# Moving the SBUF buffers of a two-layer encoder kernel to multiples of 512 bytes

## The edit

A buffer `lead` of 96 floats (384 bytes) in each partition goes ahead of all others, and a buffer `gap` of 64 floats (256 bytes) between `blank` and `junk`. Neither is ever read or written. The constants are lengthened from 984 to 1024 floats in each partition (3936 to 4096 bytes), with the last 40 unused; their load grows by 160 bytes for each partition, and the views of the payload end where they did. By the sizes of the buffers, everything from `raw` to `cst`, which began 128 bytes past a multiple of 512, now begins at a multiple; `junk`, the attention buffers and the SwiGLU rows, which began 224 bytes past one, do too. `small` begins 256 bytes past one. No instruction is added or taken away.

```diff
--- before.py
+++ after.py
@@ -65,7 +65,9 @@
 C_SIN = C_COS + T * HD
 C_SLOT = C_SIN + T * HD
 C_ROW = C_SLOT + E
-C_ALL = C_ROW + T * TOP_K * 4
+C_END = C_ROW + T * TOP_K * 4
+C_ALL = 8 * P
+LEAD, GAP = 96, 64
 NOWHERE = 1e6
 
 
@@ -78,7 +80,7 @@
     c[:, C_ONES:C_ONES + P] = 1.0
     c[:, C_TRI:C_TRI + E * E] = np.tril(np.ones((E, E)), -1).reshape(1, -1)
     c[:, C_SLOT:C_SLOT + E] = SEQ * np.arange(E)
-    row = c[:, C_ROW:].reshape(P, T, TOP_K, 4)
+    row = c[:, C_ROW:C_END].reshape(P, T, TOP_K, 4)
     token = np.arange(T)[None, :] * P + np.arange(P)[:, None]
     for k in range(TOP_K):
         row[:, :, k, 0], row[:, :, k, 1] = token, TOP_K * token + k
@@ -113,6 +115,7 @@
             return ctx.enter_context(nc.semaphore(name))
 
 
+        ctx.enter_context(nc.sbuf_tensor("lead", [P, LEAD], F32))
         raw = sb("raw", [P, RAW, PK, COLS])
         w_hi = sb("w_hi", [P, SPLIT, PK, COLS], F32R)
         w_lo = sb("w_lo", [P, SPLIT, PK, COLS], F32R)
@@ -125,6 +128,7 @@
         wr = sb("wr", [P, KC, E])
         small = sb("small", [P, 64])
         blank = sb("blank", [P, E * SEQ // P, 4])
+        ctx.enter_context(nc.sbuf_tensor("gap", [P, GAP], F32))
         junk = sb("junk", [P, D], mybir.dt.bfloat16)
         ident = cst[:, C_IDENT:C_IDENT + P]
         sumsq = small[:, 40:44].rearrange("p (t j) -> p t j", t=T)
@@ -449,7 +453,7 @@
 
             pool.wait_ge(slots_ready, 1)
             pool.wait_ge(table_blank, 16)
-            payload = cst[:, C_ROW:C_ALL].rearrange("p (t k c) -> p t k c", t=T, k=TOP_K)
+            payload = cst[:, C_ROW:C_END].rearrange("p (t k c) -> p t k c", t=T, k=TOP_K)
             for t in range(T):
                 for k in range(TOP_K):
                     pool.indirect_dma_start(
```

## The program it belongs to

```python
def swiglu(h, w_gate, w_up, w_down):
    return (jax.nn.silu(h @ w_gate) * (h @ w_up)) @ w_down

def reference(x, ...):
    h = x
    for i in range(2):
        a = rmsnorm(h, norm_g[i, 0])
        a = neighborhood_attention(a, ...) if i == 0 else axial_gqa(a, ...)
        h = h + rmsnorm(a, norm_g[i, 1])
        f = rmsnorm(h, norm_g[i, 2])
        f = swiglu(f, ...) if i == 0 else moe_swiglu(f, ...)   # top 2 of 8 experts, width 3584
        h = h + rmsnorm(f, norm_g[i, 3])
    return h
```

## Baseline

| what | value |
|---|---|
| median of 3 executions | 1679.23 us (1678.2 to 1682.17) |
| the profiled execution: its own time, its span | 1677.96 us, 1676.1 us |
| TensorE matmul busy | 1563.7 us, 93% |
| VectorE busy | 1167.8 us, 70% |
| ScalarE busy | 978.6 us, 58% |
| mean granted TensorE clock | 0.975 of full speed |
| DMA | 441.90 MB, mean 264 GB/s |
| last part of the experts (1150 to 1600 us) | DMA share 1.01, 366 GB/s |

### One profiled run, no edit

The page is one execution under the profiler, slowest core; times in us unless marked ns, Lnnn a source line. Parts: engine busy times, 40 slices in busy tenths (PEclk is TensorE's granted clock), DMA queues, the critical chain, the costliest instruction groups (busy, mean ns, idle before and its releaser), DMA issues.

```text
span 1676.1 us, 19532 instructions
## 1 busy us (share of the span) xinstructions
PE 1563.7 (93%) x7406; PEld 1289.3 (77%) x7407; DVE 1167.8 (70%) x888; ACT 978.6 (58%) x832; POOL 103.1 (6%) x76
## 2 busy tenths in 40 slices
PE   2998999999877999999998999999999999999995
PEld 2977788887666788788886788788888888887884
DVE  3755545445775788454444688788888888887885
ACT  2355443334475577443434577677777777776774
POOL 4500000000001200000000000000101001000000
PEclk9999999999997899999999899999999999999998
DMA  9841555554422799655555799999999999999993
GB/s 243 275 135 63 193 189 186 176 200 152 151 76 88 261 383 364 240 188 176 182 194 195 269 362 370 347 364 362 380 374 356 383 365 369 374 373 320 368 361 139
DMA packets 221783, 441.90 MB, mean 264 GB/s; under 512 B 10536, under 2 KB 10696, under 8 KB 221712
## 3 DMA queue, kind: packets, MB, share of 16 engines
q1 hardware_dynamic: 214608, 427.91, 72.6%
q0 software_dynamic: 7104, 12.98, 2.9%
HBM read 442.09 MB, written 10.53 MB: 270 GB/s over the span
## 4 chain that ended last, share of the span: by engine, by line
PE 87%; DVE 6%; DMA 2%; ACT 2%; issue 1%; SPq 0%; ACTq 0%; POOL 0%; POOLq 0%; DVEq 0%
PE ps L1147 27%; PE ps L1148 27%; PE ps L1149 27%; DVE w_lo L791 3%; DMA raw<-in_na_w_qkv 2%; PE ps L1490 1%; ACT w_hi L507 1%; PE ps L1247 1%; PE ps L1284 1%; PE ps L1261 1%; DVE sc L910 1%; DVE sc L894 1%; PE ps L1324 0%; DVE h L851 0%; PE ps L1326 0%
## 5 line engine op out<-in xcount | busy, mean ns | idle before, releaser
L791 DVE TENSOR_TENSOR w_lo<-raw,w_hi 128x2048 fp32r<-128x2048 f32 x404 | 941.8, 2335 | 354.6 <-ACT w_hi L507 352.4
L507 ACT ACTIVATE w_hi<-raw 128x2048 fp32r<-128x2048 f32 x404 | 773.5, 1915 | 352.2 <-PE ps L1149 320.4
L1147 PE MATMUL ps<-w_hi,act_hi 128*128 128x512 f32 x1376 | 546.0, 397 | 28.1 <-issue 15.8
L1148 PE MATMUL ps<-w_lo,act_hi 128*128 128x512 f32 x1376 | 539.6, 392 | 0.0
L1149 PE MATMUL ps<-w_hi,act_lo 128*128 128x512 f32 x1376 | 539.1, 392 | 0.0
L1147 PEld LDWEIGHTS ps<-w_hi,act_hi 128*128 128x128 f32 x1376 | 260.4, 189 | 86.4 <-issue 23.2
L1149 PEld LDWEIGHTS ps<-w_hi,act_lo 128*128 128x128 f32 x1376 | 260.4, 189 | 55.9
L1148 PEld LDWEIGHTS ps<-w_lo,act_hi 128*128 128x128 f32 x1376 | 260.8, 190 | 52.7
L1147 PE MATMUL ps<-w_hi,hT_hi 128*128 128x512 f32 x616 | 246.1, 400 | 0.0
L1149 PE MATMUL ps<-w_hi,hT_lo 128*128 128x512 f32 x616 | 244.1, 396 | 0.0
L1148 PE MATMUL ps<-w_lo,hT_hi 128*128 128x512 f32 x616 | 244.0, 396 | 0.0
(11 more groups left out here) (164 smaller groups left out, 854.4 us busy)
## 6 DMA issues: line engine op xcount, KB each, us to landing
raw<-in_moe_w_gate SPq DMA_DIRECT2D x112, 1024.0 KB, 7.3
raw<-in_moe_w_up SPq DMA_DIRECT2D x112, 1024.0 KB, 7.3
raw<-in_moe_w_down SPq DMA_DIRECT2D x112, 1024.0 KB, 7.1
raw<-in_ffn_w_gate SPq DMA_DIRECT2D x14, 1024.0 KB, 5.0
raw<-in_ffn_w_up SPq DMA_DIRECT2D x14, 1024.0 KB, 5.0
raw<-in_ffn_w_down SPq DMA_DIRECT2D x14, 1024.0 KB, 5.0
raw<-in_na_w_qkv SPq DMA_DIRECT2D x12, 1024.0 KB, 19.0
raw<-in_gqa_w_qkv SPq DMA_DIRECT2D x6, 1024.0 KB, 5.2
```

The costliest lines, as they stand in the source:

```text
L507: act.activation(w_hi[:, n % SPLIT], raw[:, n % RAW], ACT.Copy).then_inc(hi_ready, 1)
L791: dve.tensor_tensor(w_lo[:, n % SPLIT], raw[:, n % RAW], w_hi[:, n % SPLIT].bitcast(F32), ALU.subtract).then_inc(lo_ready, 1)
L1147: pe.matmul(out, hi, wh, start=start, stop=False)
L1148: pe.matmul(out, hi, wl, start=False, stop=False)
```

## A guess before measuring

The prediction took TensorE to bound the kernel almost everywhere, with only the loads at the start giving a counted gain: 1679.2 - 1 = 1678 us, range 1671 to 1684 us.

## Timing with the edit

Faster: a run takes 1.1% less time than it did.

The changed kernel takes 1660.4 us as the median of 4 executions (1657.83 to 1662.28), against 1678.72 us (1674.89 to 1682.17) of the kernel before. The ratio is 0.9894, with a 95% interval of 0.987 to 0.9918. It is faster by 1.1%. The profiled executions have spans of 1660.4 and 1676.1 us, a difference of 15.7 us.

The account below looks back on a forecast made before the run.

Parts of the forecast that it names:

- TensorE bounds the kernel: Almost everywhere: the chain that ended last is 87% TensorE, and ScalarE's weight copies wait for it to give buffers back.
- An offset can't matter, because the rate of TensorE hardly moved with the traffic: TensorE's instructions: one every 221 and 225 ns at 187 and 366 GB/s, so no contention another offset would remove, 0 us.
- The strongest way to the other side: Weight products: rows straddling 512 bytes cost each of 5976 matmuls 5 ns; 30 us less, 1649 us; chance of faster 0.2.
- Faster copies of ScalarE and VectorE are worth 0 us: Pieces take 1915 and 2335 ns against TensorE's about 2700 ns, so faster accesses are off the path, about 0 us.
- The start gives 1 us: Loads on the path only at the start, 32.53 us: aligned 2 KB rows landing sooner, counted as 1 us.
- The longer constants cost 0.1 us: Load of the constants: 20 KB more, 0.1 us at 187 GB/s.
- the 5% that the prediction allowed for: Loads at the start: if aligned 2 KB rows landed 5% sooner, 1.6 us would be gained; 1 us was counted.

## Afterwards

### Why the prediction was wrong

The prediction was no change, 1678 us, within 1671 to 1684 us; the kernel took 1660.4 us, 1.1% less than before.

**The main cause.** The matmuls of the down products read a stationary block of `hT` (the hidden rows, `hT_hi` and `hT_lo`) and moving rows of `w` (the weights, `w_hi` and `w_lo`). Before, the two stood at places that differed by 96 bytes modulo 256 (224 and 128 bytes past a multiple of 512), and a matmul took 397 ns in the median and started 234 ns after the one ahead of it; where the places agree modulo 256 it takes 389 or 390 ns and starts 227 ns after. With 1848 such matmuls on the path, 7 ns each are an estimate of 13 us. Differences of 32 and 64 bytes, which lengthen the distance between starts by 6 ns (an estimate of 11 us), cost 9.6 and 9.9 us: the changed kernel with `hT` alone moved by 32 bytes took 1669.95 us instead of 1660.4, and with it moved by 64 bytes 1670.32 us. The second cause, 5.3 us, is the load of the attention bias at the start. Moving only these two things in the kernel before, the bias to a multiple of 512 and `hT` to the place 128 past where the weights were, gave 1659.73 us, all of the change's gain with every other buffer left off the multiples. The places of the constants, `raw`, `w`, the activations, `junk` and the other buffers had no part in the time that can be measured.

**TensorE bounds the kernel: right.** It made up 87% of the chain before and after.

**An offset can't matter, because the rate of TensorE hardly moved with the traffic: wrong, and the step that failed.** The prediction took the 221 and 225 ns for each instruction in two stretches, saw that they hardly grew when twice the bytes arrived, and put 0 us on the offsets. Traffic of the DMA was the wrong thing to vary. The averages also mixed two kinds of matmul. The page before, read by group, has them apart:

```profile
L1148 PE MATMUL ps<-w_lo,act_hi 128*128 128x512 f32 x1376 | 539.6, 392 | 0.0
...
L1148 PE MATMUL ps<-w_lo,hT_hi 128*128 128x512 f32 x616 | 244.0, 396 | 0.0
```

Two groups of the same shape, the same moving buffer and the same line differ by 4 ns in the mean, with no idle time before either, and the difference that the lines show is the stationary buffer. The means understate it, since some matmuls on `act` ran at 1.2 GHz (up to 632 ns; the granted clock from 520 to 560 us was 0.66 on average); the medians are 389 and 397. That would have led to the buffer's address. Of the stationary buffers, `act` (the activations) stood at the same place as `w`, 128 past, `hT` 96 bytes further.

**The strongest way to the other side: right that an address can slow matmuls, wrong in which condition and in the size.** It was that rows straddling a multiple of 512 cost the matmuls, all 5976 of them, 5 ns each, 30 us in all. A straddle costs nothing here: with stationary and moving rows both 128 past, the `hT` matmuls took 393, 390 and 390 ns in the mean, against 393, 390 and 389 ns with both at multiples. Only 1848 matmuls were longer, by 6 or 7 ns in the mean.

**Faster copies of ScalarE and VectorE are worth 0 us: not put to the test.** The copies did not become faster (1915 and 2335 ns before, 1915 and 2334 after), so the runs don't show what it would have been worth.

**The start gives 1 us: the right place, but another cause, and sized too small, 5.3 us.** The prediction thought of the weight rows of 2 KB landing sooner. What delays the weights is the load of the bias, 12 transfers of 256 KB, written as rows of 256 bytes; before, each began 224 bytes past a multiple of 256. The busy time by stretch shows all DMA engines taken and few bytes moved between 12 and 24 us before the change, and more after it:

```profile
12.00:24.00 12.00, 1.89 (x9) 1.48 (x8) 1.80 (x3) 2.96 (x4) 0.48 (x1) 1.00 1.05 199
```

```profile
12.00:24.00 12.00, 2.00 (x10) 1.57 (x8) 4.13 (x4) 3.51 (x5) 0.50 (x1) 0.74 1.04 259
```

The share is 1.05 and 1.04, the rate 199 and 259 GB/s. The same packets of the software queue, which carries the bias and two gains took 49.6% of the 16 engines' first 40 us before and 39.6% after, 19.8 and 15.8 us:

```profile
q0 software_dynamic: 1248, 4.20, 49.6%
```

```profile
q0 software_dynamic: 1248, 4.20, 39.6%
```

With the bias alone put back to its old place in the changed kernel, the software queue took 50.1%, the rate from 12 to 24 us was 202 GB/s, the first load on the chain took 32.82 us instead of 27.25, and the kernel 1667.93 us. The raw pieces, at multiples of 512 in that run and 128 past in the run that moved only bias and `hT` (27.57 us), don't set this time.

Their own place may matter once the bias has landed. From 36 to 40 us, with the weights alone on fully taken engines, the rate was 387 GB/s before and 409 GB/s after the change, and 387 GB/s in the changed kernel with `hT` moved by 256 bytes, in this order:

```profile
36.00:40.00 4.00, 0.00 (x0) 0.00 (x0) 2.89 (x1) 2.53 (x2) 3.76 (x1) 0.54 1.05 387
```

```profile
36.00:40.00 4.00, 2.26 (x10) 2.29 (x11) 4.00 (x2) 1.28 (x1) 4.00 (x1) 0.50 1.05 409
```

```profile
36.00:40.00 4.00, 2.57 (x12) 2.60 (x13) 4.00 (x2) 1.24 (x1) 4.00 (x1) 0.50 1.05 387
```

All three kernels with raw rows 128 past had 383 to 390 GB/s in such stretches. Of the five with raw rows at multiples of 512, four had about 409 GB/s, which would be the 5% that the prediction allowed for, and the one shown last did not. So it is open whether the place of the raw rows sets this rate; the kernel's time didn't show it, as the run that moved only bias and `hT` was as fast as the changed kernel.

The Trainium skill, page "DMA: Bandwidth & Descriptors", section "How a descriptor splits into AXI transactions", states of what a transaction reads that it starts at a multiple of 256 bytes, and that the bytes ahead of the wanted ones cost beats of 32 bytes all the same. If that holds for the side that writes SBUF too, a row of 256 bytes that starts at 224 takes 15 beats in place of 8, and the trace agrees in direction, with 5.6 us for the 12288 rows (12 times 256 KB over 256 bytes). With the 16 ports of 850 MHz of the same page of the Trainium skill, section "Where 436 GB/s comes from", 7 beats more for each row are an estimate of 6.3 us, if the rows are spread evenly over the ports. The same rule of the Trainium skill gives a raw row of 2 KB that starts 128 past 68 beats in place of 64, 6% more; 409 against 387 GB/s would fit it, and the 387 GB/s of the changed kernel with `hT` moved by 256 bytes does not.

**The longer constants cost 0.1 us: not contradicted, and too small to be seen.**

**What stays open.** The runs show the condition, places that agree modulo 256, and not what inside TensorE or SBUF makes it so. Differences of 32, 64, 96 and 128 bytes cost 4 to 8 ns in the median; others, apart from 0 and 256, were not tried. Only `hT` was moved against `w`; the matmuls on the activations agreed in every kernel. That the first buffer began 128 bytes past a multiple of 512 is not in any trace: the absolute places rest on it, the differences between buffers only on their sizes. Some 0.4 us between the two traces are not assigned. The spans differ by 15.7 us and the medians by 18.3 us; the estimate of 13 us for the down products and the 5.3 us of the start together fit the medians. The profiled execution after ran more of its matmuls on activations at 1.2 GHz, some 3 us, but the spread of the executions is as large as that gap.

### What to carry to other kernels

Where a kernel lives on back-to-back matmuls, compare the durations of groups that have the same shape and differ only in a buffer; a few ns over thousands of matmuls are a per cent. Let stationary and moving float32r operands start at the same place modulo 256 bytes in their partitions: the place itself is free, and one gap in front of one buffer was enough for this. That is shown for a 128x128 stationary operand and 512 moving columns alone, with the stationary one moved. Start a buffer that a DMA fills with rows of 256 bytes at a multiple of 256, above all when its load shares the engines with the first data that everything waits for.

### What the runs showed of the hardware

Two things were unexpected. A float32r matmul with a 128x128 stationary operand and 512 moving columns took 389 or 390 ns in the median, and started 227 ns after the one ahead, when both operands stood at the same place modulo 256 bytes, and 393 to 397 ns, with 232 to 234 ns between starts, when they differed by 32, 64, 96 or 128 bytes; the weight loads themselves read 188 ns in both cases. And 3 MB of bias in rows of 256 bytes, placed 224 past a multiple of 256, held the DMA engines long enough to delay the weights that shared the engines by 5.6 us (32.82 against 27.25 us, with only the bias moved).
